# A hybrid decoder layer with three raw places for dense weight units instead of four

**Profiler page.** The page is one execution under the profiler, slowest core; times in us unless marked ns, Lnnn a source line. Parts: engine busy times, 40 slices in busy tenths (PEclk is TensorE's granted clock), DMA queues, the critical chain, the costliest instruction groups (busy, mean ns, idle before and its releaser), DMA issues.

```text
span 523.6 us, 7711 instructions
## 1 busy us (share of the span) xinstructions
PE 508.1 (97%) x3035; PEld 351.0 (67%) x3035; DVE 247.9 (47%) x435; ACT 209.9 (40%) x252; POOL 212.8 (41%) x190
## 2 busy tenths in 40 slices
PE   8999999999999999999999989999999999999995
PEld 8899989899987888777778853345434543454344
DVE  4699635648312987885975682203020311031106
ACT  4453693442554666888871380102010201020103
POOL 8387898677455897676991000000000000000001
PEclk9999999999999999999999999999999999999998
DMA  9865645634432563645999699999999999999992
GB/s 285 232 185 155 201 140 185 182 89 155 127 116 84 180 209 132 242 159 185 402 409 421 246 362 389 424 421 421 419 422 421 422 419 422 421 422 419 424 378 81
DMA packets 50342, 149.31 MB, mean 285 GB/s; under 512 B 6433, under 2 KB 22914, under 8 KB 38274
## 3 DMA queue, kind: packets, MB, share of 16 engines
q1 hardware_dynamic: 49056, 148.50, 75.2%
q10 hardware_dynamic: 1250, 0.31, 0.3%
HBM read 147.76 MB, written 1.05 MB: 284 GB/s over the span
## 4 chain that ended last, share of the span: by engine, by line
PE 85%; DVE 5%; ACT 4%; POOL 3%; issue 2%; DMA 1%; DVEq 0%; SPq 0%; ACTq 0%; POOLq 0%
PE ps L1629 32%; PE ps L1193 13%; PE ps L1149 11%; PE ps L1160 6%; POOL w_lo L739 3%; PE ps L1596 3%; PE ps L1115 3%; PE ps L1531 3%; PE ps L1654 3%; PE ps L1541 1%; PE ps L1354 1%; DMA ring<-in_w_in_dram 1%; PE ps L1421 1%; ACT w_hi L785 1%; PE ps L1343 1%
## 5 line engine op out<-in xcount | busy, mean ns | idle before, releaser
L739 POOL TENSOR_TENSOR w_lo<-ring,w_hi 128x512 fp32r<-128x512 f32 x136 | 180.7, 1360 | 58.8 <-ACT w_hi L785 57.9
L773 POOL TENSOR_TENSOR ring<-ring,dn 128x512 f32<-128x512 f32 x2 | 2.6, 1280 | 240.4 <-ACT ring L1105 240.3
L785 ACT ACTIVATE w_hi<-ring 128x2048 fp32r<-128x2048 f32 x35 | 67.0, 1916 | 46.8 <-PE ps L1193 16.8
L1629 PE MATMUL ps<-ring,qk 128*64 128x512 f32 x320 | 80.6, 593 | 0.0
L1149 PE MATMUL ps<-xh,w_hi 128*128 128x256 f32 x240 | 60.5, 292 | 0.0
L1149 PE MATMUL ps<-xl,w_hi 128*128 128x256 f32 x240 | 58.4, 283 | 0.0
L1629 PEld LDWEIGHTS ps<-ring,qk 128*64 128x64 f32 x320 | 25.8, 137 | 44.8 <-issue 44.6
L2159 DVE TENSOR_TENSOR yT<-yT,ps 128x512 f32<-128x512 f32 x8 | 5.5, 689 | 94.9 <-PE ps L1629 94.9
L1149 PEld LDWEIGHTS ps<-xh,w_hi 128*128 128x128 f32 x240 | 45.9, 191 | 1.5 <-issue 0.9
L1149 PEld LDWEIGHTS ps<-xl,w_hi 128*128 128x128 f32 x240 | 46.0, 192 | 0.5 <-issue 0.5
L1193 PE MATMUL ps<-w_hi,xh 128*128 128x512 f32 x112 | 45.0, 402 | 0.0
(11 more groups left out here) (350 smaller groups left out, 994.7 us busy)
## 6 DMA issues: line engine op xcount, KB each, us to landing
ring<-in_moe_w_dram SPq DMA_DIRECT2D x58, 1024.0 KB, 18.5
dn<-in_moe_w_dram SPq DMA_DIRECT2D x18, 1024.0 KB, 21.2
ring<-in_w_in_dram SPq DMA_DIRECT2D x17, 1024.0 KB, 6.5
ring<-in_w_merge_dram SPq DMA_DIRECT2D x12, 1024.0 KB, 5.1
tmp<-in_moe_w_dram SPq DMA_DIRECT2D x10, 1024.0 KB, 17.4
late_home<-in_moe_w_dram SPq DMA_DIRECT2D x4, 1024.0 KB, 21.0
xin<-in_moe_w_dram SPq DMA_DIRECT2D x4, 1024.0 KB, 22.6
ring<-in_w_up_dn_dram SPq DMA_DIRECT2D x2, 1024.0 KB, 6.4
```

The lines of the kernel that those rows point to most:

```text
L739: last = nc.gpsimd.tensor_tensor(lo_place(n)[:, part], raw_unit(n)[:, part], hi_place(n)[:, part].bitcast(F32), ALU.subtract)
L785: nc.scalar.activation(hi_place(n), raw_unit(n), ACT.Copy).then_inc(S["hi_ready"], 1)
L1629: last = mm(dst[e * SLOTS:(e + 1) * SLOTS, :], lhsT[:, half * steps + k, e * SLOTS:(e + 1) * SLOTS], w[:, k, n * 512:(n + 1) * 512], start ...
```

**Starting point.**

| what | value |
|---|---|
| three runs | 524.37, 526.6 and 1028.39 us, median 526.6 us |
| the profiled execution | 525.28 us, span 523.6 us |
| PE busy | 508.1 us (97%), 3035 matmuls |
| DVE, ACT, POOL busy | 247.9, 209.9, 212.8 us |
| granted TensorE clock, mean | 0.997 |
| moved by DMA | 149.31 MB, mean 285 GB/s |
| DMA rate in the ten slices from 327 to 458 us | 419 to 424 GB/s |
| issue of the first experts' half (SyncE's timeline) | 210.17 us |

**Task.**

```python
def hybrid_mixer(x, w_in, ..., w_up_dn, w_up_sb, w_up_lru, w_merge, b_merge, w_out):
    proj = x @ w_in                                # (256, 1024) @ (1024, 4616)
    (dn_q, dn_k, dn_v, dn_z, dn_b, dn_a, sb_q, sb_k, sb_v, lru_x, lru_y) = jnp.split(proj, IN_SPLITS, axis=-1)
...
    y_a = gated_rms_norm(gated_delta_rule(q, k, v, g, beta), dn_z, dn_norm_w)
    y_b = stick_breaking_attention(sb_q, sb_k, sb_v)
    y_c = jax.nn.gelu(lru_y) * rg_lru(xc, lru_w_a, lru_b_a, lru_w_x, lru_b_x, lru_lambda)
    gates = jax.nn.sigmoid(x @ w_merge + b_merge).reshape(B, T, N_BRANCH, D)
    merged = gates[:, :, 0] * (y_a @ w_up_dn) + gates[:, :, 1] * (y_b @ w_up_sb) + gates[:, :, 2] * (y_c @ w_up_lru)
    return merged @ w_out

def grouped_moe(x, w_router, b_router, w1, w3, w2):
...                                                # top-1 group of 4, then top-2 experts of 4 in it
    h = jax.nn.silu(jnp.einsum('nd,edf->nef', xf, w1)) * jnp.einsum('nd,edf->nef', xf, w3)
    y = jnp.einsum('nef,efd->nd', (h * gate[:, :, None]), w2)
    return y.reshape(B, T, D)

def reference(x, ...):                             # one layer
    x = layer_norm(DEEPNORM_ALPHA * x + hybrid_mixer(x, ...), ln1_g, ln1_b)
    x = layer_norm(DEEPNORM_ALPHA * x + grouped_moe(x, ...), ln2_g, ln2_b)
    return x
```

**Modification.**

`RAW_SLOTS` is 3: dense units go round ring halves (0, 0), (0, 1) and (1, 0), and ring half (1, 1) is the home of the experts' halves 0, 20, 40 and so on. Half 0 is issued ahead of unit 8, after the router's loads. The home in `tmp4` takes half 5 and ring half (1, 0) half 7. In the tail of the dense stages, the loads of up unit 5 and of the last two output units come after waits that stand one unit later.

```diff
--- before.py
+++ after.py
@@ -67,7 +67,7 @@
 DENSE_SLOTS = 3
 RING = 6
 UNIT = 2048
-RAW_SLOTS = 4
+RAW_SLOTS = 3
 HI_SLOTS = 2
 LO_PART = 512
 
@@ -441,11 +441,14 @@
         def own_home(n):
             return n in (OUT0, OUT0 + 1)
 
+        def ring_half(slot, half):
+            return ring[:, slot, half * UNIT:(half + 1) * UNIT]
+
         def raw_unit(n):
             if own_home(n):
                 return flat(dn[:, 2 + 2 * (n - OUT0):4 + 2 * (n - OUT0), :])
             v = raw_no(n)
-            return ring[:, v % RAW_SLOTS // 2, v % 2 * UNIT:(v % 2 + 1) * UNIT]
+            return ring_half(v % RAW_SLOTS // 2, v % RAW_SLOTS % 2)
 
         def lo_place(n):
             return out_lo[n - OUT0] if own_home(n) else w_lo[:, raw_no(n) % RAW_SLOTS, :]
@@ -453,12 +456,9 @@
         def hi_place(n):
             return w_hi[:, n % HI_SLOTS, :] if n < OUT0 else out_hi[n - OUT0]
 
-        def ring_half(slot, half):
-            return ring[:, slot, half * UNIT:(half + 1) * UNIT]
-
-
-        places = [flat(tmp4[:, 2:4, :]), ring_half(3, 0), ring_half(4, 1), ring_half(3, 1), ring_half(5, 0),
-                  ring_half(1, 0), ring_half(2, 0), ring_half(1, 1), ring_half(4, 0), ring_half(2, 1),
+
+        places = [ring_half(1, 1), ring_half(3, 0), ring_half(4, 1), ring_half(3, 1), ring_half(5, 0),
+                  flat(tmp4[:, 2:4, :]), ring_half(2, 0), ring_half(1, 0), ring_half(4, 0), ring_half(2, 1),
                   ring_half(5, 1), flat(dn[:, 0:2, :]), flat(tmp4[:, 0:2, :]), flat(dn[:, 4:6, :]),
                   ring_half(0, 0), ring_half(0, 1), flat(dn[:, 6:8, :]), late_home[:], flat(dn[:, 2:4, :]), flat(xin[:])]
 
@@ -583,7 +583,7 @@
             for n in range(UP0 + 5):
                 if n >= RAW_SLOTS:
                     wait_used(sp, n - RAW_SLOTS)
-                if n - RAW_SLOTS == n_dense.index(30):
+                if n == 8:
 
                     load_half(0)
                 if n == 2:
@@ -607,22 +607,22 @@
             sp.wait_ge(S["yb_psum"], 1)
             load_dense(OUT0)
             wait_used(sp, UP0 + 1)
-            load_dense(UP0 + 5)
             load_dense(OUT0 + 1)
             load_half(1)
             wait_used(sp, UP0 + 2)
-            load_dense(OUT0 + 2)
+            load_dense(UP0 + 5)
             sp.wait_ge(S["merged_ready"], 2 * TC)
             load_half(2)
             sp.wait_ge(S["yc_ready"], 1)
             load_half(3)
             wait_used(sp, UP0 + 3)
-            load_dense(OUT0 + 3)
+            load_dense(OUT0 + 2)
             for row, w in ((ln_g_row, ln1_g), (ln_b_row, ln1_b)):
                 sp.dma_start(row[:], w[0].partition_broadcast(P)).then_inc(S["params_in"], 16)
             sp.wait_ge(S["merged_ready"], 4 * TC)
             load_half(4)
             wait_used(sp, UP0 + 4)
+            load_dense(OUT0 + 3)
             load_half(5)
             load_half(6)
             wait_used(sp, UP0 + 5)
```

**Outcome.** The edit cost 3.4% of the run time.

The changed kernel takes 543.09 us (median of 4 runs, 542.86 to 543.75) against 525.49 us for the kernel before, a ratio of 1.0345, 95% interval [1.0327, 1.0362]. It is slower, by 17.6 us, where 530 us was forecast with a range of 526 to 535 us. One of the four runs of the kernel before took 1028.39 us; the ratio leaves it out. The profiled execution of the changed kernel took 543.75 us, with a span of 542.0 us against 523.6 us.

What follows compares the result with a forecast made beforehand. TensorE was taken to set the pace until near 230 us and in the experts' stage. 526.6 us plus a 4 us stall at unit 8 gave 530.6, rounded down to 530 us, range 526 to 535 us.

Steps and rivals of the forecast that it cites:

- the change acts through the loads of the dense units: Dense stages: with three places, unit n's load is issued when TensorE has used unit n-3, one unit later than before.
- unit 8: Early stage, near 61 to 69 us: its load comes too late and TensorE stalls for about 4 us.
- the later order around the up and output units: Tail of the dense stages: delays three loads that have several us of slack, costing 0 to 1 us.
- 5.5 us of delay against 1.6 us of slack: At unit 8: later release behind 2.5 us of router's loads and the experts' half (0.45 us issue, 2.5 us transfer).
- the transfer of the experts' 1 MB: Ahead of unit 8's load: 1.05 MB at 422 GB/s, put at about 2.5 us.
- The general loop: Early stage: a place's loop takes about 15.7 us against 17.3 us for three units, so ordinary units fit.
- The gain of nothing: Experts' stage: 20 places before and after, TensorE does not wait for the weights, so the early half gains 0 us.
- Nothing later gives it back: After unit 8: the stall of about 4 us stays to the end, since TensorE stays the busy engine.

Runs made afterwards that it cites:

- the last kernel with three places: Changed kernel with small loads early, up unit 5 and third output unit ahead of experts' halves 1 to 3, and half 0 issued before unit 30: 526.28 us, ratio 1.0026.

**Why the prediction was wrong.**

SyncE issues the weights and small loads in one order, and with three raw places instead of four the load of a dense unit (1 MB of weights; units 0 to 29 are the input and gate weights, then come up units 0 to 5 and four output units) waits for TensorE one unit longer. The main cause of the 17.6 us is three tiny loads, 12 KB in all, that stand in this order behind such a wait: with them alone put back, 10.7 of the 17.6 us were gone. Most of the rest is a crowd of 1 MB loads ahead of the output products.

- **The main cause was missed.** The prediction said that the change acts through the loads of the dense units, and took unit 8 for the only one that comes too late. It put the three tiny loads at nothing and did not name them. They came 6.7 us later (16.19 to 22.88 us). TensorE waited 8.4 us for the chain of small VectorE instructions that needs them, and ran 3.5 us longer behind it, at a granted clock of 0.50. Shown from both sides: with these loads alone put back the changed kernel took 532.4 instead of 543.1 us, and with these loads alone made late the kernel with four places took 537.25 us (one run) instead of 525.33 us.
- **The tail was mis-sized.** The prediction said that the later order around the up and output units delays three loads that have several us of slack, 0 to 1 us. This failed: the stretch from the first up products to the output products grew by 6.3 us. One more wait in the order of loads bunched five of them, so that up unit 5 landed after 11.49 us, with 4 MB ahead of it, where the same kind of load took 5.1 us (median) before the change. Of the 6.3 us, 3.6 us are the wait itself (that is what it costs in the kernel with the small loads put back, where the clock stayed at 1.00) and about 2.8 us are matmuls at a lower clock: 2.08, 1.71 and 2.91 us for groups that take 1.19, 0.87 and 1.84 us. With up unit 5 issued ahead of the second output unit and the experts' weights it landed after 6.6 us, but only 2.4 us came back, as the third output unit then landed after 12.48 us.
- **Unit 8 was right in kind and four times too large.** The forecast was a stall of 4 us, from 5.5 us of delay against 1.6 us of slack. It measured 0.95 us. SyncE needed 2.2 us and not 3 us for the loads ahead of it. The term that was most mis-sized is the transfer of the experts' 1 MB ahead of it, put at 2.5 us: the unit landed after 6.86 us, and after 5.7 us in the kernel where this 1 MB is loaded later, so it cost about 1 us of landing. In that kernel the step at unit 8 is 0.
- **The general loop was right, within 1.0 us.** A prefetch of three units instead of four fits: with the small loads early, the tail in order and the experts' first 1 MB late, the kernel took 526.28 us against 525.32 us with four places.
- **The gain of nothing was right.** The experts' stage runs from 311.65 us to the end at 523.6 us before, and from 330.14 to 542.0 us after: 211.9 us in both. Loading the first of the experts' weights 150 us earlier shortens nothing.
- "Nothing later gives it back" was right too: TensorE is 11.9 us behind at the last products of unit 8 (77.02 against 65.12 us) and 12.2 us at the first up products (246.03 against 233.86 us).

The sum of the forecast was +4 us. The chain says 12.2 us up to unit 5, 0.95 us at unit 8 and 6.3 us in the tail, less 1.2 us of an earlier start, which is the 18.4 us between the spans within 0.2 us.

**What to carry to other kernels.**

When one queue issues all loads in program order, a smaller ring moves every load behind its waits, the tiny ones too: list all that stand behind each wait, and for each ask who needs it next and with what slack, beginning with the smallest. After such a change look at how many MB are issued together; a load needed soon goes ahead of bulk loads that nobody needs yet, and then the next one needed is looked at, since the wait can be handed on to it. Count a wait of TensorE at its length plus the slower matmuls that may follow it, here 8.4 + 3.5 us.

**What the runs showed of the hardware that was not expected.**

- A delay grew by contention. A VectorE chain that began 2.2 us late ended 8.4 us late, as more of its 128x12 instructions took 1.2 us instead of 0.17 us, beside GpSimd's subtractions of 1.29 us each that make the lower parts.
- The clock after a similar wait was not the same in every run. In the tail of the changed kernel TensorE was busy for 4.73 us of 9 us and the granted clock was 0.86, and 0.56 in the 5 us behind. With only the small loads put back it was busy for 4.76 us of 9 us at the same point of the work, and the clock stayed at 1.00. At the router's matmuls it was busy for 6.74 us of 9 us in the kernel before, with a clock of 1.00 then and behind, and for 6.62 us of 9 us in the last kernel with three places, with 1.00 and then 0.74; the work from the output products to the experts took 1.4 us longer there. What decides it was not tried.
- A 1 MB load took 5.1 us before the change (median of the 12 loads of the gate weights, most of them 7 to 8 us apart), and 11.5 to 15 us with four or five others of its size issued in the 7 us before it.
